# A decoder layer on eight cores: weight products formed on chip, token-major softmax, interleaved halves, DMA transposes

## The diff under test

The program is a new one for the same reference and the same split over cores. It forms three weight products on chip: key times query weight (`a_fold`, the scores then come straight from h), pooling map times projection weight, and value times output weight (`fold_piece`); the last two are kept in HBM for the second half. Softmax has tokens on the partitions, with a maximum (`score`, `Soft`); the probabilities are transposed by DMA. The DMA also transposes the normed tiles of the second half (8), of both feed-forward norms (16) and of the probabilities (16); the first half's h and the memory still go through TensorE. The second half's norm, conv and scores are laid between the first half's later stages; both feed-forward parts come last, with the whole `w_down` loaded once. x after the mixer goes to HBM and back. At the start, matmuls on a constant tile are put into the gaps (`warm`), and the first projections run in blocks.

```diff
-HALO = 16
+HALO = 20
+B3 = TH // 3
+    a_scr = nc.dram_tensor("a_scr", [P, 8 * D], BF16, kind="Internal")
+    pc_scr = nc.dram_tensor("pc_scr", [4, P, SW], BF16, kind="Internal")
+    vo_scr = nc.dram_tensor("vo_scr", [4, P, SW], BF16, kind="Internal")
+    x1_scr = nc.dram_tensor("x1_scr", [2, NT, P, D], F32, kind="Internal")
...
+    def dma_transpose(b, dst, dkeys):
+        src = hbt(b)
+        plan.op("sp", lambda e: e.dma_start_transpose(out=dst, in_=src[:, :]), reads=[b.key()], writes=dkeys, dma=True)
...
+    def score(H, i):
+        for kc in range(KC):
+            for hp in range(2):
+                mms.append((bank(b + hp), H.rhs(kc, i * P, P), V_A[H.hf][0][:, kc, hp * 512:(hp + 1) * 512],
+                            kc == 0, kc == KC - 1))
...
+        dve(lambda e: e.tensor_reduce(out=sm[:, c:c + 4], in_=bank(b, 2).rearrange("p (h m) -> p h m", h=4),
+                                      axis=AX.X, op=ALU.max, negate=True), kB(b, 2), [("sm", c)])
+        for h in range(4):
+            act(lambda e, h=h: e.activation(out=ex[:, h * 256:(h + 1) * 256], in_=PS[:, b * 512 + h * 256:b * 512 + (h + 1) * 256],
+                                            func=AF.Exp, bias=sm[:, c + h:c + h + 1], scale=1.0,
+                                            accum_out=sm[:, c + 4 + h:c + 5 + h]),
+                kB(b, 2) + [("sm", c)], ek + [("sm", c + 4 + h)])
...
+    def score_t(hf, hbi, i):
+        dma_transpose(hbi, V_PT[hf][0][:, :, i * P:(i + 1) * P], V_PT[hf][1])
...
+    def merge_chunk(hf, H, j, S, hook):
+        u = proj(sGa, jj, H).run()
+        u = fixed(sCo, jj, zT, kA(A_Z, 8)).run()
+        u = proj(sPC, jj, H, halo=(hf == 0)).run()
+        u = proj(sGp, jj, H).run()
...
+        u = proj(sGx, jj, H).run()
+        u = fixed(sVO, jj, V_PT[hf][0], V_PT[hf][1]).run()
...
+    def a_fold(slots, between):
+        for h in range(4):
+            for hlf in range(2):
+                for q in range(4):
+                    for dc in range(2):
+                        mms.append((PS[:, b * 512 + q * 256:b * 512 + (q + 1) * 256],
+                                    rg(s, dc * D + kc * P, dc * D + (kc + 1) * P), kT[:, 2 * h + dc, :],
+                                    dc == 0, dc == 1))
...
+    def fold_piece(g, sPT, sXO, dst, which, hlf):
+        for q in range(4):
+            for c2 in range(2):
+                if which == 0:
+                    l, r = rg(sPT, c2 * D + kc * P, c2 * D + (kc + 1) * P), wpool[:, g, c2, :]
+                else:
+                    l = vT[:, 2 * h + c2, mc * P:(mc + 1) * P]
+                    r = rg(sXO, (2 * h + c2) * 256, (2 * h + c2 + 1) * 256)
...
+    def warm(n):
+        pe([(bank(7), wb[:, 0:P], wb[:, 0:512], True, True) for _ in range(n)], [("T", 4)], kB(7, 1))
...
+    warm(4)
+    a1(0)
+    a2(0)
...
+    uc = [proj(cs[0][0], jj, H0, halo=True) for jj in range(2)]
+    uc[0].block(0)
+    uc[1].block(0)
...
+    kv_proj(ws["k"], kT, "kT")
+    ws["q"] = [slot_load(w_qt_d[h]) for h in range(4)]
+    ws["v"] = [slot_load(w_kv_d[4 + g]) for g in range(4)]
+    conv_units(0, H0, 2, cs[1])
+    a_fold(ws["q"], {})
+    conv_units(0, H0, 3, cs[1])
+    kv_proj(ws["v"], vT, "vT")
...
+    for j in range(4, 8):
+        conv_units(0, H0, j, cs[j // 2], [f0, None, (lambda k=k: s_step(H0, k + 1))])
...
+    merge(0, H0, folded)
...
+    op = Pipe(o_begin, lambda b, i: c_trans(b, i))
+    order = [[0, 1, 2], [3, 4, 5], [6, 7, None], [None]]
+    for j in range(4):
+        bt = [(lambda i=i: op.step(i)) for i in order[j]]
+        conv_units(1, H1, j, cs[j // 2], bt)
+    for j in range(4, 8):
+        conv_units(1, H1, j, cs[j // 2], [(lambda k=k: s_step(H1, k)), None, (lambda k=k: s_step(H1, k + 1))])
+    merge(1, H1, None)
...
+    ffn(0)
+    ffn(1)
```

More of the change, by code:

```diff
@@ L14 @@
 TM = 1024
-HALO = 16
+HALO = 20
 TH = TM + HALO
+B3 = TH // 3
+TOK0 = 32
+HC = TOK0 + TM
 NT = TM // P
@@ new lines, in xb, with kX, xs, kXs @@
+    def xb(i):
+        return atoms(A_X + 2 * i, 2).bitcast(F32)
+    def kX(i):
+        return kA(A_X + 2 * i, 2)
+    def xs(i):
+        return atoms(A_P + 2 * i, 2).bitcast(F32)
+    def kXs(i):
+        return kA(A_P + 2 * i, 2)
+    wpool = atoms(42, 2).rearrange("p (g k n) -> p g k n", g=4, k=2)
+    memT = atoms(40, 2).rearrange("p (k t) -> p k t", k=KC)
+    VP, VM = (PT, kA(A_P, 8)), (mT, kA(A_M, 8))
+    V_A, V_PT, V_M = (VM, VP), (VP, VM), (VM, VP)
+    T = [sb("tmp%d" % i, (P, TH), F32) for i in range(7)]
@@ L135, in build_program @@
+    grow, ones = T[0][0:1, 0:D], T[1][0:1, 0:P]
     gBs = [sb("gB%d" % i, (P, D), F32) for i in range(2)]
     hb = [sb("hb%d" % i, (P, D), BF16) for i in range(4)]
-    junk = sb("junk", (P, D), BF16)
     kT = sb("kT", (P, KC, NMEM), BF16)
[L139 to L143, removed]
+    vT = sb("vT", (P, KC, NMEM), BF16)
@@ new lines, in banks, with kB, bank, __init__ @@
+    def banks(n):
+        p = st["pb"]
+        while True:
+            if p + n > 8:
+                p = 0
+            if any((p + i) in held for i in range(n)):
+                p += 1
+                continue
+            st["pb"] = (p + n) % 8
+            return p
+    def kB(b, n):
+        return [("B", i) for i in range(b, b + n)]
+    def bank(b, n=1):
+        return PS[:, b * 512:(b + n) * 512]
+    gen = {}
+    class Ref:
+        def __init__(self, kind, i):
+            self.kind, self.i = kind, i
+            self.g = gen[(kind, i)] = gen.get((kind, i), 0) + 1
+        def key(self):
+            assert gen[(self.kind, self.i)] == self.g, (self.kind, self.i)
+            return (self.kind, self.i)
@@ new lines, in pe, with __init__, rhs, keys @@
+        plan.op("pe", fn, reads=reads, writes=writes)
+    class Half:
+        def __init__(self, hf):
+            self.hf = hf
+        def rhs(self, kc, a, n):
+            if self.hf == 0:
+                return HA[:, kc, TOK0 + a:TOK0 + a + n]
+            return HB[:, kc, a:a + n]
+        def keys(self, a, n):
+            t0, t1 = a // P, (a + n - 1) // P
+            if self.hf == 0:
+                return [("HA", t + 1) for t in range(max(t0, 0), t1 + 1)] + ([("HA", 0)] if a < 0 else [])
+            return kA(A_H, 8)
@@ new lines, in build_program, with __init__, block, run @@
+    H0, H1 = Half(0), Half(1)
+    FIRST = ((0, HALO + 3 * P), (HALO + 3 * P, 3 * P), (HALO + 6 * P, 2 * P))
+    kHA = [("HA", t) for t in range(NT + 1)]
+    class Unit:
+        def __init__(self, w, slot, src, halo=False):
+            self.w, self.slot = w, slot
+            self.src = src
+            self.halo = halo
+            self.n = 3 if halo else 2
+            self.early = False
+            self.b = banks(self.n)
+        def block(self, i):
+            off, step = FIRST[i]
+            a = off - HALO
+            rhs, keys = self.src
+            o = PS[:, (self.b + i) * 512:(self.b + i) * 512 + step]
+            pe([(o, self.w(kc), rhs(kc, a, step), kc == 0, kc == KC - 1) for kc in range(KC)],
+               [self.slot.key()] + keys(a, step), kB(self.b + i, 1))
+        def run(self):
+            step = B3 if self.halo else 512
+            off = HALO if self.halo else 0
+            rhs, keys = self.src
@@ L253, in new_stat, with ps @@
-    def new_stat():
+                for i in range(self.n):
+                    o = PS[:, (self.b + i) * 512:(self.b + i) * 512 + step]
+                    mms.append((o, self.w(kc), rhs(kc, i * step - off, step), kc == 0, kc == KC - 1))
+            pe(mms, [self.slot.key()] + keys(-off, TM + off), kB(self.b, self.n))
+            return self
+        def ps(self):
+            if self.halo:
+                return bank(self.b, 3).rearrange("p (n c) -> p n c", n=3)[:, :, 0:B3]
+            return bank(self.b, 2)
@@ L271, in transpose_tile, with sq, rstd @@
-    def transpose_tile(src_bf, src_keys, rows, dstT, c0, dst_keys, on_dve=False):
-        m = next_pu()
+        if c + n > 32:
+            st["stat"] += 32 - c
+            c = 0
+        st["stat"] += n
+        return c
+    def sq(src, keys, c, rows=P):
+        b = next_hb()
+        junk = hbt(b)[:rows, :]
+        act(lambda e: e.activation(out=junk, in_=src, func=AF.Square, accum_out=stat[:rows, c:c + 1]),
+            keys, [b.key(), ("st", c)])
+        return b
+    def rstd(c, n, rows=P):
+        sd, rs = stat[:rows, 32 + c:32 + c + n], stat[:rows, 64 + c:64 + c + n]
+        act(lambda e: e.activation(out=sd, in_=stat[:rows, c:c + n], func=AF.Sqrt, bias=EPS, scale=1.0 / D),
+            [("st", c + i) for i in range(n)], [("st", 32 + c + i) for i in range(n)])
+        dve(lambda e: e.reciprocal(out=rs, in_=sd), [("st", 32 + c + i) for i in range(n)],
+            [("st", 64 + c + i) for i in range(n)])
@@ new lines, in build_program, with __init__, finish @@
+    class Soft:
+        def __init__(self, c, ex, ek):
+            self.c, self.ex, self.ek = c, ex, ek
+        def finish(self):
+            c, ex, ek = self.c, self.ex, self.ek
```

(309 more changed lines are left out.)

961 lines of the change are left out of this document (368 added, 593 removed).

## The program it belongs to

```python
h = rms_norm(x, norm_mix)
b_a, c_a, u_a, u_p, q_x, g_a, g_p, g_x = split(h @ w_in)       # 8 x 1024 columns
y_a = (b_a * causal_dwconv3(c_a * u_a, conv_w)) @ w_conv_out
pooled = trailing_mean(u_p, windows 2/4/8/16 by group) - u_p
y_p = (pooled @ w_pool[group]) * pool_scale                     # 4 groups of 256
k, v = split(rms_norm(mem, norm_mem) @ w_kv)                    # 256 memory tokens, 4 heads of 256
y_x = (softmax(q_x @ k.T / 16) @ v) @ w_xattn_out
x = x + (sigmoid(g_a)*y_a + sigmoid(g_p)*y_p + sigmoid(g_x)*y_x) @ w_out
h = rms_norm(x, norm_ffn)
x = x + (silu(h @ w_gate) * (h @ w_up)) @ w_down                # inner width 2816
out = rms_norm(x, norm_final)
```

## Where the time went without the edit

| | |
|---|---|
| time, median of 3 runs | 1210.81 us (1210.72 to 1211.09) |
| profiled execution: own time, span of the slowest core | 1209.65 us, 1208.1 us |
| granted TensorE clock, mean of each core | 0.997 to 0.998 |
| TensorE matmul (PE) busy | 1151.4 us, 95% |
| VectorE (DVE), ScalarE (ACT) busy | 512.1 us (42%), 298.4 us (25%) |
| chain that ended last | PE 80%, DVE 10%, DMA 4%, issue 3%, ACT 2% |
| HBM read, written | 192.10 MB, 8.39 MB |

### Its profile

One profiled execution on the slowest core, in us unless ns is written; L12 is line 12 of the kernel. 1 busy time (PEld: TensorE's weight loads), 2 busy tenths in 40 slices (PEclk: granted clock), 3 DMA queues, 4 the chain that ended last, 5 costly groups with the idle time before them and its releaser, 6 DMA issues.

```text
span 1208.1 us, 14601 instructions; the slowest of 8 cores (1206.3 to 1208.1 us)
## 1 busy us (share of the span) xinstructions
PE 1151.4 (95%) x5615; PEld 535.1 (44%) x5720; DVE 512.1 (42%) x504; ACT 298.4 (25%) x412; POOL 77.5 (6%) x150
## 2 busy tenths in 40 slices
PE   2999999999999999999999999999999989999997
PEld 1454444444444444444444444444444444444443
DVE  4117888633336122212460778863333621221135
ACT  5432322211115211011463222221111431101122
POOL 2110000000000100100000000000000010000000
PEclk9999999999999999999999999999999999999998
DMA  9998433245543980099654333325553398009103
GB/s 236 193 166 144 70 53 54 43 79 87 88 91 119 167 138 1 12 153 176 164 177 79 67 58 68 50 38 88 87 88 79 113 151 137 1 1 152 31 18 122
DMA packets 29140, 115.95 MB, mean 96 GB/s; under 512 B 3200, under 2 KB 3328, under 8 KB 28560
## 3 DMA queue, kind: packets, MB, share of 16 engines
q0 software_dynamic: 21024, 85.50, 43.0%
q1 hardware_dynamic: 8048, 29.51, 7.3%
HBM read 192.10 MB, written 8.39 MB: 166 GB/s over the span
## 4 chain that ended last, share of the span: by engine, by line
PE 80%; DVE 10%; DMA 4%; issue 3%; ACT 2%; DVEq 0%; SPq 0%; ACTq 0%
PE ps L182 79%; DMA arena<-x 3%; DVE rden L558 2%; DVE tmp L477 1%; DVE tmp L474 1%; DVE tmp L508 1%; DVE tmp L512 1%; DVE tmp L467 1%; DVE arena L519 1%; DVE tmp L504 1%; PE ps L277 1%; ACT junk L262 1%; DVE arena L561 1%; DMA tmp<-x 1%; ACT tmp L472 0%
## 5 line engine op out<-in xcount | busy, mean ns | idle before, releaser
L182 PE MATMUL ps<-arena,ring 128*128 128x512 bf16 (+1 forms) x4074 | 869.0, 369 | 19.5 <-ACT arena L284 3.8
L182 PEld LDWEIGHTS ps<-arena,ring 128*128 128x128 bf16 x4160 | 392.4, 98 | 487.7 <-issue 24.1
L717 DVE TENSOR_TENSOR arena<-ps,tmp 128x1024 bf16<-128x1024 f32 x44 | 53.9, 1225 | 254.5 <-PE ps L182 239.8
L182 PE MATMUL ps<-arena 128*128 128x512 bf16 x689 | 152.5, 379 | 0.8
L714 ACT ACTIVATE tmp<-ps 128x1024 f32<-128x1024 f32 x44 | 45.0, 1023 | 319.4 <-PE ps L182 319.4
L182 PEld LDWEIGHTS ps<-arena 128*128 128x128 bf16 x704 | 68.7, 98 | 81.9
L735 DVE TENSOR_TENSOR arena<-ps,arena 128x1024 f32<-128x1024 f32 x32 | 39.2, 1224 | 80.5 <-PE ps L182 80.5
L175 POOL DMA_DIRECT2D ring<-w_in x64 | 33.9, 530 | 470.2 <-PE ps L182 418.6
L262 ACT ACTIVATE junk<-arena 128x1024 bf16<-128x1024 f32 x40 | 42.1, 1052 | 63.8 <-DVE stat L266 27.4
L182 PE MATMUL ps<-ring,arena 128*128 128x512 bf16 x256 | 56.9, 379 | 0.3 <-DVE stat L266 0.3
L558 DVE RECIPROCAL rden<-ps 128x512 f32<-128x512 f32 x16 | 53.6, 3347 | 0.0
(11 more groups left out here) (72 smaller groups left out, 582.5 us busy)
## 6 DMA issues: line engine op xcount, KB each, us to landing
ring<-w_in POOLq DMA_DIRECT2D x64, 512.0 KB, 7.3
ring<-w_gate_up POOLq DMA_DIRECT2D x44, 512.0 KB, 25.3
arena<-w_down POOLq DMA_DIRECT2D x4, 2816.0 KB, 21.7
arena<-x SPq DMA_DIRECT2D x4, 2048.0 KB, 18.8
out<-tmp SPq DMA_DIRECT2D x16, 512.0 KB, 2.9
arena<-x SPq DMA_DIRECT2D x8, 512.0 KB, 13.8
ring<-w_kv POOLq DMA_DIRECT2D x8, 512.0 KB, 27.9
ring<-w_conv_out POOLq DMA_DIRECT2D x8, 512.0 KB, 6.2
```

Source lines behind the costliest of these rows:

```text
L182: ins = e.matmul(o, l, r, start=s0, stop=s1)
L717: dve(lambda e, u=u, sg=sg, c=c: e.tensor_tensor(out=actT[:, c, :], in0=PU[u][:, 0:TM], in1=sg[:, 0:TM], op=ALU.mult), reads=[("PU", u), ( ...
```

## Measured

Change in run time: -4.7%.

| | before | after |
|---|---|---|
| median of four runs | 1210.95 us (1210.72 to 1211.14) | 1163.3 us (1147.99 to 1172.15) |
| ratio to the kernel before, 95% interval | | 0.9532 (0.9471 to 0.9592) |
| profiled execution: own time, span | 1209.65, 1208.1 us | 1155.09, 1153.5 us |
| TensorE busy, idle on the slowest core | 1151.4, 56.7 us | 1117.5, 36.0 us |
| TensorE without the start's helpers (below) | 1151.4 us | 1106.9 us |

The account below looks back on a forecast made before the run. TensorE was taken to bound the kernel, busy 1151.4 of 1208.1 us. About 1103 us of work left plus 33 us idle gave 1136, and 2 us outside the span made 1138 us, 8 times in 10 between 1115 and 1168.

Parts of the forecast that it names:

- the sum: Whole kernel: about 1103 us of TensorE work plus 33 us of idle time, 1136 us, and 2 us outside the span.
- Folds: Projections, scores, value product and pooling map: 256 full-width matmuls leave, 256 of half width come, minus 28 us.
- the halo: 192 matmuls of 16 columns become three even blocks; their 33 us overlap their neighbours, so only minus 4 us.
- TensorE's work in all: TensorE over the whole kernel: about 1103 us of work after the change, from 1151.4 us busy before.
- Transposes moved to DMA: 192 of 280 TensorE transposes go to the DMA queues, at 0.086 us each, minus 16 us.
- Start: Kernel start: still waits for x and the norms, but takes first projections in blocks; about 15 us idle.
- New weight waits: Twelve slots for key, value and query folds come early, when the queues are full: 5 us of new waits.
- The end: End of the kernel: costs 5 us of TensorE idle time.
- The rest: Remaining idle time: 8 us, since norms between stages now run under the other half's matmuls.
- the way to the other side: 40 DMA transposes could each take some 10 us of the weights' queues, ending near 1220 us; slower given 0.05.

## Looking back

### Why the prediction was right, and where it was off

It forecast 1138 us (1115 to 1168) for a kernel that takes about 1154 us by the ratio: the direction and the mechanism were right, and the sum missed a stall of one buffer and some work that its trace didn't show.

The main cause is that TensorE, busy for 95% of the time before, has less to do. Its work on the slowest core fell by 44.5 us (1151.4 to 1106.9, without the constant matmuls and the spreading of a gain row, 10.6 us); idle time and these helpers together fell from 56.7 to 46.6 us. Both make the 54.6 us between the two profiled executions. On the cores where every matmul is recorded the work fell by about 47.5 us, and idle time with the helpers by about 14 where there was no stall; what the new order and the new start each brought to the latter, no run separates.

*Folds, minus 28 us and 4 for the halo, by counting matmuls at 0.222 and 0.111 us.* Held: with the 17 us of the transposes taken off, 27 us of the 44.5 are left for it, or 30.5 of the 47.5 (the halo's share by itself is not shown). With two of the three products undone TensorE's work rose by 14.4 us, where the count gives 13.5. With all three undone the kernel took 1253.7 us, with 85 us of TensorE idle. By the trace some of that is cover that the count didn't see, since a score tile of 0.9 us no longer hides the softmax behind it; how much is not shown, as that layout has other waits too.

TensorE's pace in the steady part is 3.45 us for 16 full-width matmuls, 0.216 us each. The Trainium skill (TensorE: Matmul & The Clock Gate, the section "Wait — 56ns, not 53.3ns?") gives 215.7 ns at the full clock; the trace agrees.

*TensorE's work in all, 1103 us.* Some 7 us too low, for a reason that the sum didn't check: the trace that it started from lacks 105 of 5720 matmuls. The complete cores of the kernel before were busy for 1157.3 to 1158.3 us and not for 1151.4, with 48 to 51 us of idle time and not 57.

*Transposes moved to DMA, minus 16 us.* Held: the rows fell by 17.1 us, and with all 40 put back on TensorE the undisturbed cores ended 25 us later, since 16 of them, those of the probabilities, didn't exist before.

*Start, 15 us of idle left.* Held as idle time: 9.0 us were idle and 6.9 were filled with constant matmuls, and without those 15.0 us were idle. The 3.7 us for spreading the gain row were not in the sum. The constant matmuls bought nothing that shows: without them the kernel took 1147.0 us.

*New weight waits, 5 us.* Held: 4.4 us, and some 2.5 more behind it, as 32 half-width matmuls took 6.13 us at the lower clock level where 32 just before took 3.66. *The end, 5 us:* 5.7.

*The rest, 8 us of idle time.* This is the step that failed: 16.9 us on the slowest core, 8.3 of them between 210 and 300 us and about 4 of them matmuls that are not recorded. On the five complete cores without the stall it was 4 to 7 us, so the stall is the whole miss of this term. The prediction had named the DMA transposes as the way to the other side and then counted none of it. One that landed 18.7 us after its issue, among five weight loads, held ScalarE for 12.0 us and TensorE for 6.1, because ScalarE was to write into the buffer that it read. With a tile of its own for those writes, transposes as slow (17.8 to 20.3 us) held nobody. Two of the eight cores had this stall, and the slowest counts; five others ended at about 1145 us without it. Whether the cores that ended late in the executions without a trace had the same stall is not known.

So the undisturbed cores ended 9 us above the sum's 1136: 7 from matmuls missing in the trace before and 5 from the start with its helpers, less 3 from the rest. The stall put 8 more on the slowest core.

The Trainium skill (Advanced Engine Details and Errata, X-Bar Transpose (TRN2)) says that "TRN2 transpose DMAs are as fast as regular DMAs". The trace agrees in time to landing, not by bytes: at the median 4.5 us for 256 KB, beside 5.3 us for the 512 KB loads of x after the mixer. The ones issued among five or more weight loads, 14.8 to 30.7 us, are far from it.

### What to carry to other kernels

Where TensorE is busy for 95% of the time, count the matmuls that leave and those that come, width by width; that gave the gain in its work to a few us. Before reading idle time off a trace, compare the number of matmuls with that of weight loads: the records that lacked here made 6 to 7 us of work look idle. Then ask what the removed or moved work had covered, and what else shares its new queue: a DMA transpose of 4.5 us at the median took three to seven times that among five or more weight loads, and it costs time wherever an in-order engine waits to reuse its source. Give such an engine a buffer of its own. Before filling gaps to keep the clock up, find which wait ends last behind them: here the weight loads took most of it back.

### What the runs showed of the hardware

- The granted clock fell to the lower of its two levels while TensorE stood: for 4.4 us before 90.5 us (granted 0.50 from 89 to 95 us; 32 half-width matmuls in 6.13 us instead of 3.66), and for 6.1 us before 287.2 us (0.50 from 284 to 290 us).
- 8 x 128 columns of transposes cost 0.60 us of TensorE for a tile (0.075 us each), in two programs 22 to 25 us for 40 tiles.
- DMA transposes of 128x1024 bf16 landed after 14.8 to 30.7 us when five or more weight loads were under way or issued within 3 us of them, after 3.0 to 7.8 us when none was (all cores of the profiled execution of after).
- All eight cores ran dense matmuls at a mean granted clock of 0.993 to 0.998 in that execution.
